# Earlier tap weights, a later norm shift, regrouped weight splits, and a GpSimd power for the root of five norms

## What was changed

The tap weights of conv tiles 0 to 2 are built in the output stages of layer 0 and not at the head of the conv block. TensorE asks for the conv norm's shift before the third tile's taps and not before the second's, and all shares and squares follow one tile later; 8 dummy matmuls stand ahead of the squares and not 32. In the conv output TensorE does all eight tiles before the norm's shares; both engines that split take conv output chunk 7 at the first tile, and VectorE takes no further chunk until the tiles are done, then one, and the rest behind the norm. The reciprocal root of the variance, which was Sqrt on ScalarE and a reciprocal on VectorE, is one power (exponent -0.5) on GpSimd; VectorE adds epsilon. ScalarE's Sqrt table goes. Not shown below: the semaphore `ln_sd` is dropped, and the old body of `tap_weights` is only moved.

```diff
     v_rstd = sb("v_rstd", [P, 2])[0]
-    minus_half = sb("minus_half", [P, 2])[0]
+    minus_half = sb("minus_half", [P, TX])[0]
     g_sum = sb("g_sum", [GATES, TX])[0]
...
             if e < 4:
-                for step in ((ln_var, e + 1), (ln_sd, e + 1), (ln_rstd, e + 1), (ln_t, KT * e + 1)):
+                for step in ((ln_var, e + 1), (ln_rstd, e + 1), (ln_t, KT * e + 1)):
                     pe.wait_ge(*step)
...
                 norm_shift(e)
+            if first == AT_ONCE:
+                for m in range(first, KT):
+                    linear((name, m))
+                for k in range(KT - 2):
+                    norm_share(e, k)
+                    stay_busy(7, BUSY)
+                first = KT
             for m in range(first, KT):
...
                     norm_share(e, k)
-                    if m == first == AT_ONCE:
-                        stay_busy(7, BUSY)
             norm_share(e, KT - 2)
...
                         linear(("conv_value", c + 3))
-                    if c == 1:
+                    if c == 2:
                         norm_shift(2)
                     taps(c)
-                    if c >= 2:
-                        norm_share(2, c - 2)
+                    if c >= 3:
+                        norm_share(2, c - 3)
+                norm_share(2, KT - 3)
                 norm_share(2, KT - 2)
-                stay_busy(7, 4 * BUSY)
+                stay_busy(7, BUSY)
                 norm_squares(2)
...
         def norm_square(e, k):
...
             t = NORM_T[e]
-            if k == (KT - 2 if e == 2 else 0):
-                nc.scalar.activation(table[:], eps[:], ACT.Sqrt)
+            if e == 2 and k == KT - 2:
+                nc.scalar.activation(table[:], eps[:], ACT.Silu)
             if k == 0 and e != 2:
...
             nc.scalar.activation(rstd[:, 0:t], ps[:, 6, 0:t], ACT.Square).then_inc(ln_mean, 1)
-            act.wait_ge(ln_var, e + 1)
-            nc.scalar.activation(rstd[:, 0:t], rstd[:, 0:t], ACT.Sqrt, bias=eps[:]).then_inc(ln_sd, 1)
             if e < 4:
...
         def outputs(name):
             for m in range(KT):
-                upto(linear_ahead[STEP[name, m]], act)
+                upto(after((name, KT - 1)) if name == "conv_out" and m == 0 else linear_ahead[STEP[name, m]], act)
                 if m:
...
                     lo_copy(("conv_value", c))
-                    if c == 4:
+                    if c == 5:
                         norm_shifted(2)
...
                         nc.scalar.copy(rep[lag_rows(g, 1), c, g, 1:REP_W], rep[lag_rows(g, 0), c, g, 0:REP_W - 1]).then_inc(rep_ok, 1)
-                    if c >= 4:
-                        norm_square(2, c - 4)
-                for k in range(KT - 4, KT):
+                    if c >= 5:
+                        norm_square(2, c - 5)
+                for k in range(KT - 5, KT):
                     norm_square(2, k)
...
             dve.wait_ge(ln_sums, 2 * e + 2)
-            nc.vector.tensor_tensor(rstd[:, 0:t], ps[:, 7, 0:t], rstd[:, 0:t], ALU.subtract).then_inc(ln_var, 1)
+            nc.vector.scalar_tensor_tensor(out=rstd[:, 0:t], in0=ps[:, 7, 0:t], scalar=EPS, in1=rstd[:, 0:t],
+                                           op0=ALU.add, op1=ALU.subtract).then_inc(ln_var, 1)
             for k in range(1, 4):
                 centered(k)
-            dve.wait_ge(ln_sd, e + 1)
-            nc.vector.reciprocal(rstd[:, 0:t], rstd[:, 0:t]).then_inc(ln_rstd, 1)
             dve.wait_ge(ln_rstd, e + 1)
...
 
+        def tap_weights(c, g):
+
+            if c == g == 0:
+                dve.wait_ge(tap_cols_ok, 2 * LAGS + 2)
+                dve.wait_ge(band_ok, LAGS)
+            if c >= TAP_SLOTS:
+                dve.wait_ge(taps_full, c - TAP_SLOTS + 1)
+            shape = [P, TAP_STEPS, BAND]
+            nc.vector.tensor_tensor(tap_w[:, c % TAP_SLOTS, g], tap_cols[:, c, g].unsqueeze(2).broadcast_to(shape),
+                                    band[:].unsqueeze(1).broadcast_to(shape), ALU.mult).then_inc(tap_w_ok, 1)
+
         def outputs(name):
...
             for m in range(KT):
-                upto(linear_ahead[STEP[name, m]], dve)
+                if name != "conv_out":
+                    upto(linear_ahead[STEP[name, m]], dve)
+                if name == "down0" and m == 0:
+                    for g in range(LAGS):
+                        tap_weights(1, g)
                 s, x = STEP[name, m], res[:, m, 0:t]
...
                 ins.then_inc(sum_done, 1)
+                if m == 0 and name == "conv_out":
+                    upto(after(("conv_out", KT - 1)), dve)
+                if m == 0 and name in ("w_out", "down0"):
+                    for g in range(LAGS):
+                        tap_weights(0 if name == "w_out" else 2, g)
                 if m == 0:
...
                     square_sum(e, m - 2)
+            if name == "conv_out":
+                upto(after(("gate1", 0)), dve)
             norm(e)
-
-        def tap_weights(c, g):
...
         def convolved(c):
...
                     nc.vector.memset(rep[lag_rows(g, 1), :, g, 0:1], 0.0)
-                for c in range(3):
-                    for g in range(LAGS):
-                        tap_weights(c, g)
                 for c in range(KT):
...
                             tap_weights(c + 1, g)
-                    if c >= 5:
-                        square_sum(2, c - 4)
+                    if c >= 6:
+                        square_sum(2, c - 5)
                 for c in range(KT - 3, KT):
                     convolved(c)
-                    if c < KT - 1:
-                        square_sum(2, c - 1)
+                    if c == KT - 3:
+                        square_sum(2, 3)
+                    if c == KT - 2:
+                        square_sum(2, 4)
+                        square_sum(2, 5)
                 norm(2)
...
 
+        def norm_rstd(e):
+
+            t = NORM_T[e]
+            pool.wait_ge(ln_var, e + 1)
+            nc.gpsimd.tensor_tensor(rstd[:, 0:t], rstd[:, 0:t], minus_half[:, 0:t], ALU.pow).then_inc(ln_rstd, 1)
+
         def norm_casts(e):
+            norm_rstd(e)
             for k in range(KT):
...
             hidden_parts(1, f)
+        norm_rstd(4)
```

More of the change, by code:

```diff
@@ L324, in build @@
         "s_full", "s_add", "p_exp", "p_norm", "pt_full", "pt_out", "pv_done", "o_odd_ok", "o_sum_ok", "o_hi", "o_lo")
-    ln_first, ln_shift, ln_d0, ln_pre, ln_sq, ln_sqsum, ln_sums, ln_mean, ln_sub, ln_var, ln_sd, ln_rstd = sem(
-        "ln_first", "ln_shift", "ln_d0", "ln_pre", "ln_sq", "ln_sqsum", "ln_sums", "ln_mean", "ln_sub", "ln_var", "ln_sd",
+    ln_first, ln_shift, ln_d0, ln_pre, ln_sq, ln_sqsum, ln_sums, ln_mean, ln_sub, ln_var, ln_rstd = sem(
+        "ln_first", "ln_shift", "ln_d0", "ln_pre", "ln_sq", "ln_sqsum", "ln_sums", "ln_mean", "ln_sub", "ln_var",
         "ln_rstd")
@@ L1664, in pool_program @@
         pool.wait_ge(half_ok, 1)
-        nc.gpsimd.tensor_tensor(v_rstd[:], v_rstd[:], minus_half[:], ALU.pow).then_inc(gv_rstd, 1)
+        nc.gpsimd.tensor_tensor(v_rstd[:], v_rstd[:], minus_half[:, 0:2], ALU.pow).then_inc(gv_rstd, 1)
         pool.wait_ge(lin_full, STEP["u", 3] + 1)
```

## The computation

```python
def layer_norm(x, g, b, eps=1e-5):
    mu = jnp.mean(x, axis=-1, keepdims=True)
    var = jnp.mean(jnp.square(x - mu), axis=-1, keepdims=True)
    return (x - mu) * lax.rsqrt(var + eps) * g + b

def conv_module(x, w_in, b_in, dw_w, dw_b, ln_g, ln_b, w_out, b_out):
    C = w_out.shape[0]                                  # 1024
    h = x @ w_in + b_in
    h = h[..., :C] * jax.nn.sigmoid(h[..., C:])
    h = causal_depthwise_conv(h, dw_w) + dw_b           # 31 taps
    h = jax.nn.silu(layer_norm(h, ln_g, ln_b))
    return h @ w_out + b_out

def swiglu(x, w_gate, w_up, w_down):                    # hidden 2816
    return (jax.nn.silu(x @ w_gate) * (x @ w_up)) @ w_down

for layer in range(2):
    y = hybrid_mixer(x, ...) if layer == 0 else conv_module(x, ...)
    x = layer_norm(ALPHA * x + y, ...)
    x = layer_norm(ALPHA * x + swiglu(x, ...), ...)
```

## Baseline

| | |
|---|---|
| median of 2 runs | 592.24 us (590.12 to 594.37) |
| the profiled execution | 590.96 us |
| its span on the slowest core | 589.2 us |
| busy: TensorE, VectorE, ScalarE, GpSimd | 532.7, 441.1, 368.7, 76.6 us |
| conv block (projections and taps) | about 357 to 431 us |
| conv output; then FFN 1 | 438 to 461 us; from 466 us |
| tap-weight builds on VectorE | 16, 1,220 ns each |
| dummy matmuls before the conv norm's squares, in the chain | 32, 1.79 us |

### Its profile

How to read it: one execution, slowest core, us unless ns; L and a number is a source line. 1 busy time by engine, 2 the same in 40 slices (tenths; PEclk the granted TensorE clock), 3 DMA queues, 4 the chain that set the end, 5 groups by cost and what they waited for, 6 DMA issues and landing times.

```text
span 589.2 us, 12032 instructions; the slowest of 8 cores (583.8 to 589.2 us)
## 1 busy us (share of the span) xinstructions
PE 532.7 (90%) x4671; PEld 467.7 (79%) x4674; DVE 441.1 (75%) x797; ACT 368.7 (63%) x690; POOL 76.6 (13%) x127
## 2 busy tenths in 40 slices
PE   5999999969999989999999998679988699997894
PEld 4557897856767878999998997579988699986893
DVE  2653423577998487999985978999447799998794
ACT  4353414476797648787766648565456778877753
POOL 5100000241000001332220001000010113322000
PEclk9999999988999989898989899799999898998987
DMA  8870456588011294899884992464303379999641
GB/s 234 252 248 1 144 104 153 151 134 247 14 70 63 80 320 154 262 320 294 284 273 163 285 339 88 127 217 155 115 2 101 115 235 313 329 327 321 225 149 36
DMA packets 39844, 109.64 MB, mean 186 GB/s; under 512 B 3667, under 2 KB 14803, under 8 KB 39619
## 3 DMA queue, kind: packets, MB, share of 16 engines
q1 hardware_dynamic: 39040, 106.41, 58.3%
q0 software_dynamic: 640, 2.09, 1.3%
q10 hardware_dynamic: 108, 0.38, 0.3%
HBM read 108.26 MB, written 0.60 MB: 185 GB/s over the span
## 4 chain that ended last, share of the span: by engine, by line
PE 56%; DVE 22%; issue 9%; ACT 8%; DMA 3%; POOL 1%; POOLq 0%; SPq 0%; ACTq 0%; DVEq 0%
PE ps L630 18%; PE ps L637 9%; DVE w_lo L399 8%; PE ps L538 5%; PE ps L831 4%; PE ps L564 4%; ACT w_hi L390 3%; PE ps L744 3%; PE ps L730 3%; PE ps L546 2%; PE ps L570 2%; DMA w_raw<-in_x_t 2%; DMA w_raw<-in_weights 2%; DVE tap_w L1511 1%; DVE late_lo L399 1%
## 5 line engine op out<-in xcount | busy, mean ns | idle before, releaser
L399 DVE TENSOR_TENSOR w_lo<-w_raw,w_hi 128x1024 bf16<-128x1024 f32 x81 | 98.7, 1234 | 21.9 <-ACT w_hi L390 21.5
L630 PE MATMUL ps<-act_r,w_hi 128*128 128x320 f32 (+1 forms) x480 | 91.5, 335 | 9.2 <-DVE sum_f L1294 5.7
L390 ACT CAST w_hi<-w_raw 128x1024 fp32r<-128x1024 f32 (+1 forms) x85 | 86.6, 1035 | 21.0 <-DMA w_raw<-in_weights 10.5
L399 DVE TENSOR_TENSOR w_lo<-late_raw,w_hi 128x1024 bf16<-128x1024 f32 x75 | 93.6, 1255 | 5.0 <-ACT w_hi L390 4.6
L630 PEld LDWEIGHTS ps<-act_r,w_hi 128*128 128x128 f32 (+1 forms) x480 | 77.0, 204 | 10.8 <-DVE sum_f L1294 5.9
L390 ACT CAST w_hi<-late_raw 128x1024 fp32r<-128x1024 f32 x75 | 77.4, 1040 | 5.8 <-PE ps L637 5.6
L630 PE MATMUL ps<-act_r_m,w_hi 128*128 128x256 f32 x352 | 54.1, 295 | 1.4 <-DVE act_r_m L1454 1.4
L630 PE MATMUL ps<-h_r,w_hi 128*128 128x320 f32 (+1 forms) x304 | 49.4, 316 | 5.0 <-ACT w_hi L390 4.6
L630 PEld LDWEIGHTS ps<-h_r,w_hi 128*128 128x128 f32 x304 | 44.9, 206 | 6.4 <-ACT w_hi L390 5.6
L630 PEld LDWEIGHTS ps<-act_r_m,w_hi 128*128 128x128 f32 x352 | 46.9, 195 | 1.9 <-issue 1.7
L1612 POOL TENSOR_TENSOR h_r<-h_f,h_r 128x320 fp32r<-128x320 f32 (+1 forms) x20 | 34.0, 1702 | 105.6 <-ACT h_r L1217 105.6
(11 more groups left out here) (244 smaller groups left out, 1025.5 us busy)
## 6 DMA issues: line engine op xcount, KB each, us to landing
w_raw<-in_weights SPq DMA_DIRECT2D x94, 512.0 KB, 5.5
late_raw<-in_weights SPq DMA_DIRECT2D x88, 512.0 KB, 5.7
w_raw<-in_x_t SPq DMA_DIRECT2D x8, 512.0 KB, 5.8
nbias<-bias_scratch SPq DMA_DIRECT2D x6, 512.0 KB, 13.1
w<-in_w SPq DMA_DIRECT2D x1, 1024.0 KB, 8.9
nbias_late<-bias_scratch SPq DMA_DIRECT2D x2, 512.0 KB, 16.1
nbias<-bias_scratch SPq DMA_DIRECT2D x8, 112.0 KB, 10.6
res<-in_x_own POOLq DMA_DIRECT2D x1, 640.0 KB, 6.1
```

The costliest lines, as they stand in the source:

```text
L390: nc.scalar.copy(out, raw).then_inc(hi_done, 1)
L399: e.tensor_tensor(lo_part(c, 0, c.cols), raw, hi_part(c, 0, c.cols), ALU.subtract).then_inc(c.lo[0], 1)
L630: nc.tensor.matmul(ps[0:m, b, 0:2 * t], hi_part(c, o_, o_ + m), x(k)[0], start=(k == 0), stop=False)
```

## A guess before measuring

Bounds differ by place: VectorE at the conv block's start and in the conv output, DMA in the FFN. About -9 us to the conv norm, nothing net from the conv output, power neutral or slightly losing: 583 us, range 577 to 604.

## Measured

The edit cost 15.2% of the run time.

The changed kernel takes 681.96 us (median of 11 runs, 680.41 to 683.49) against 591.17 us (10 runs): a ratio of 1.1524, 95% interval 1.150 to 1.1549, so 91 us slower. Executions in which cores of one die ran at a lower clock are left out (one of four of the new order with the old root, three of four of the tap builds alone, from whose trace only cores of the other die are read).

The account below looks back on a forecast made before the run.

Parts of the forecast that it names:

- the step that failed: Five norms: GpSimd's power takes 1.5 to 2.5 us against 1.78 for root and reciprocal; changes nothing or loses a little.
- the way to slower: Norms: power time grows by column; at 60 ns each, some 8 us per norm, kernel about 615 us; over-2%-slower chance 0.30.
- about 9 for all but the power: Up to the conv norm: earlier tap builds, later shift and fewer dummies, less extra shares, give about 9 us; conv output nets nothing.
- all of it on the path: Five norms: the power's time, at 60 ns a column some 8 us a norm, lies all on the path.
- the tap weights built earlier: Head of conv block: six builds, 5.76 us on the chain of waits, move into earlier VectorE waits; about 5 us gained.
- the norm's shift asked for one tile later: Conv block: the norm's first matmul no longer waits for the first conv output; about 3 us gained.
- the fewer dummy matmuls: Before the conv norm's squares: twenty-four fewer dummy matmuls give 1 us.
- less 0.4: Up to the conv norm: extra shares take 0.4 us back.
- 4 us are gained there and 4 to 5 given back in FFN 1: Conv output: three or four splits move behind the norm, tiles end 4 us sooner; about three later FFN loads cost 4 to 5.
- The tap builds in layer 0: Earlier stages: the six tap-weight builds move into waits of VectorE there, with no cost counted.

## Afterwards

### Why the prediction was wrong

**The power, the step that failed.** The change takes the reciprocal root of each norm's variance with one power on GpSimd over 128 or 160 columns. The prediction took 1.5 to 2.5 us for each, from one power of two columns that took 723 ns, which it supposed to be mostly fixed. It isn't. With 64, 80, 128 and 160 columns the power took 10.5, 13.2, 20.8 and 25.9 us: about 160 ns a column and 0.3 us fixed. By that a two-column power takes 0.6 us, which fits the 0.72 that was seen; the row couldn't separate the two terms, and the prediction chose the cheap one. It had named growth by column as the way to slower, with 60 ns a column and 615 us, and over 700 us at half of 723 ns a column; the truth, 682 us, lay between the two, outside its range (577 to 604).

**The main cause of the outcome** is the five powers, 114.2 us of GpSimd, nearly all on the path. From the start of the variance to the first scaled tile the changed kernel takes 26.3 us with 160 columns and 21.2 with 128, where Sqrt and reciprocal took 2.1 and 1.8: 2 x 24.2 + 3 x 19.4 = 106.6 us. With only the power changed the kernel took 692.0 us against 585.3: 106.7. With everything but the power it took 567.0, 18.4 less than before, where the prediction had about 9 for all but the power. That it is the operation, and not GpSimd or the hand-over, a product in its place shows (0.4 us, kernel 559.2 us); that it goes by columns, the power on half of them (618.7 us, 55 us less than the whole change would take on that chip). The Trainium skill, GPSIMD Engine Reference, Performance versus the Vector engine, has about 2.6 cycles an element for a two-input elementwise operation, an estimate of 2.2 ns at its 1.2 GHz. The product here took 399 ns for 128 columns and 292 for 64, 1.7 ns a column, somewhat less than that; the power is nearly a hundred times dearer, so the rate of one operation of an engine says nothing of another.

**Nothing hid it.** The prediction called all of it on the path, and so it was: VectorE multiplies by the root first and ScalarE follows VectorE, so in a 20.8 us power TensorE did 8 dummy matmuls (0.61 us) and the DMA engines moved nothing: around the first 128-column power the next weight load waited 41.3 us for the low part that VectorE makes, which frees its buffer. TensorE's granted clock was 0.58 in it, and the 16 dummy matmuls behind it took 1.89 us, where 16 of them take 1.05 to 1.07 ahead of the conv block in the kernel before. The levels are 1.2 and 2.4 GHz; the Trainium skill, TensorE: Matmul & The Clock Gate, Part 1, says an idle array falls to the lower one, and the trace agrees with its 0.58.

**The conv block, sized too small.** The prediction had 5 us for the tap weights built earlier, 3 for the norm's shift asked for one tile later, 1 for the fewer dummy matmuls, less 0.4: 8.6, written as about 9. Without the power the stage fell from 81.7 to 66.8 us, by 14.9. On core 5, 9.9 us of that are idle time of TensorE, its two waits of 5.66 and 4.20 us at their full length, for which the prediction had 8. The other 5.0 us are busy time: 1.3 is the 24 dummies, and most of the rest is the same work at a higher clock, which the prediction left out. Behind the 5.66 us wait two projections took 5.3 us on core 5, and 6.1 on the slowest core at a granted clock of 0.57; without the wait they take 3.6 to 3.7 at 1.00. Behind the wait for the first conv output the 64 tap matmuls of the second tile took 5.19 us, and take 3.7. Not every core pays this: in the kernel before, six of the eight took 5.0 to 6.3 us for these 64 matmuls and two took 3.7, with waits of 3.1 to 4.4 us ahead of them.

The pieces also hang together. With the tap builds alone moved earlier the 5.66 us wait went, but the wait for the first conv output grew from 4.20 to 5.48 us, as TensorE arrives earlier and the first conv output doesn't by as much; the later shift then took that wait away whole. So the builds gave 6.2 us of the stage and the shift, with the fewer dummies, 8.7, where the prediction had 5 and 4.

The chain of waits of the kernel with the new order and the old root is all TensorE from the first projection to the squares; here two projections, the first tile's taps, two more projections and the second tile's taps (start, us, what):

```profile
361.21 1.21 PE ps L630 x8
362.42 0.57 PE ps L637 x8
362.99 1.21 PE ps L630 x8
364.20 0.57 PE ps L637 x8
364.77 3.64 PE ps L836 x64
368.41 1.36 PE ps L630 x8
369.77 0.57 PE ps L637 x8
370.34 1.22 PE ps L630 x8
371.56 0.57 PE ps L637 x8
372.13 3.65 PE ps L836 x64
```

**The conv output, mechanism right, sizes off.** Here VectorE's weight splits move behind the norm. The prediction said that 4 us are gained there and 4 to 5 given back in FFN 1, as the DMA loads start later. Measured: 6.4 gained, 3.0 given back, and 3.1 us net in the kernel's time (570.1 us without this part, 567.0 with it). The loads do start later: with the part the DMA engines move 49 and not 103 GB/s in the conv output, and TensorE is idle for 4.8 and not 0.9 us in the first 20 us of FFN 1. FFN 1 is paced by DMA (in its middle the DMA share is 0.99 before and 1.01 after, both at 330 GB/s).

**The tap builds in layer 0** were taken as free, and nearly were. Two of the six stand ahead of norm 0; they are on the chain of waits there (2.35 us), in a place where VectorE had been idle for 2.06 us, and norm 0's variance starts at 215.1 us against 215.3 before on the same chip. The other four stand in FFN 0, which took 129.6 and 129.7 us in the two kernels with the old root that have them early; on the same chip the power alone, with the builds left in the conv block, took 154.7 with a root that is 24.2 us longer, so 130.5 without. In the whole change, on the first chip, FFN 0 took 160.5 - 24.2 = 136.3 us against 134.1, 2.2 more; the granted clock there was 0.89 against 0.91, and how much of the 2.2 us is the builds isn't shown.

### What to carry to other kernels

A single instruction with two columns can't price one with 128: before an operation moves to GpSimd, measure it at its real width, or bound it by the whole duration divided by its columns and ask what the kernel does at that bound. A change of several pieces can hide a gain under a loss: here 18.4 us of new order lay under 106.7 us of power, and the kernel without the power takes 3% less than the kernel before. A wait of TensorE can cost the clock behind it as well as its length (behind one of the two waits here on six of eight cores), and taking one wait away can lengthen the next, so that the gain comes only when both are gone.

### What the runs showed of the hardware that was not expected

GpSimd's power took about 160 ns a column between 64 and 160 columns, 20.77 to 20.78 us for 128 columns in three different norms and in both kernels that took it whole. The plain product took 0.4 us for 128 columns. TensorE's clock is 0.58 of full in a 20 us stretch in which it does eight small matmuls.
